# Half of the first down-projection with its tokens in the array, a later rms factor in the second MLP, single stores at the end

**Profiler page.** How to read it: one execution, slowest core, us unless ns; L and a number is a source line. 1 busy time by engine, 2 the same in 40 slices (tenths; PEclk the granted TensorE clock), 3 DMA queues, 4 the chain that set the end, 5 groups by cost and what they waited for, 6 DMA issues and landing times.

```text
span 329.3 us, 5920 instructions; the slowest of 8 cores (326.8 to 329.3 us)
## 1 busy us (share of the span) xinstructions
PE 322.8 (98%) x2628; PEld 315.4 (96%) x2628; DVE 70.9 (22%) x208; ACT 54.2 (16%) x157; POOL 6.1 (2%) x19
## 2 busy tenths in 40 slices
PE   8999999999999999999999999999999999999994
PEld 5898997999999999999999999999999999999994
DVE  1412794310111111101111111841121110010000
ACT  3324362011111111111111111412121110000000
POOL 1000300100000000000000000000000000000000
PEclk9999999999999999999999999999999999999999
DMA  6989999998999999999999999899999999800000
GB/s 197 287 259 274 344 255 339 337 132 206 341 342 303 345 334 337 356 333 347 340 335 289 269 257 263 248 275 285 288 290 297 287 300 278 284 3 16 18 0 18
DMA packets 15353, 84.87 MB, mean 258 GB/s; under 512 B 2288, under 2 KB 3712, under 8 KB 5728
## 3 DMA queue, kind: packets, MB, share of 16 engines
q1 hardware_dynamic: 15056, 84.10, 84.3%
q0 software_dynamic: 272, 0.39, 0.4%
HBM read 83.72 MB, written 0.93 MB: 257 GB/s over the span
## 4 chain that ended last, share of the span: by engine, by line
PE 96%; DMA 3%; DVE 0%; issue 0%; DVEq 0%
PE acc L386 90%; DMA w_raw<-in_stream 3%; PE acc L602 2%; PE acc L467 1%; PE acc L507 1%; PE acc L493 1%; PE acc L520 0%; PE acc L453 0%; PE acc L485 0%; PE acc L404 0%; PE acc L500 0%; DVE busy L1092 0%; DVE t_sb L1046 0%; DVE residual L1048 0%; PE acc L595 0%
## 5 line engine op out<-in xcount | busy, mean ns | idle before, releaser
L386 PEld LDWEIGHTS acc<-acts,w_raw 128*128 128x128 f32 x1312 | 161.0, 190 | 3.9 <-issue 1.6
L386 PE MATMUL acc<-acts,w_raw 128*128 128x147 f32 (+4 forms) x1312 | 164.4, 287 | 0.3 <-DMA w_raw<-in_stream 0.3
L386 PE MATMUL acc<-hidden,w_raw 128*128 128x147 f32 (+1 forms) x1024 | 121.9, 282 | 0.0
L386 PEld LDWEIGHTS acc<-hidden,w_raw 128*128 128x128 f32 x1024 | 121.7, 190 | 0.0
L1039 DVE TENSOR_SCALAR s_sb<-acc 128x294 f32<-128x294 f32 (+1 forms) x32 | 14.1, 448 | 88.7 <-PE acc L386 84.7
L846 ACT ACTIVATE hidden<-s_sb 128x294 f32<-128x294 f32 (+1 forms) x32 | 13.7, 436 | 97.0 <-DVE s_sb L1039 97.0
L1046 DVE TENSOR_TENSOR t_sb<-acc,rs 128x147 f32<-128x147 f32 (+1 forms) x16 | 4.9, 304 | 104.0 <-PE acc L386 104.0
L386 PE MATMUL acc<-mix,w_raw 128*128 128x147 f32 x128 | 16.2, 288 | 0.0
L386 PEld LDWEIGHTS acc<-mix,w_raw 128*128 128x128 f32 x128 | 16.1, 190 | 0.0
L673 ACT ACTIVATE acts<-residual,params 128x147 f32<-128x147 f32 (+2 forms) x20 | 7.8, 428 | 32.7 <-DVE residual L1012 18.2
L787 ACT ACTIVATE pool_h<-residual,params 128x4 f32<-128x4 f32 x8 | 2.4, 296 | 49.0 <-DVE residual L1048 49.0
(11 more groups left out here) (126 smaller groups left out, 101.5 us busy)
## 6 DMA issues: line engine op xcount, KB each, us to landing
w_raw<-in_stream SPq DMA_DIRECT2D x75, 1024.0 KB, 11.9
w_raw<-in_stream SPq DMA_DIRECT2D x8, 256.0 KB, 6.3
residual<-in_x_cols SPq DMA_DIRECT2D x4, 276.0 KB, 5.9
w_raw<-in_stream SPq DMA_DIRECT2D x2, 512.0 KB, 4.6
out_y_cols<-residual SPq DMA_DIRECT2D x4, 132.0 KB, 3.3
masks<-in_masks SPq DMA_DIRECT2D x1, 266.0 KB, 10.3
const<-in_const SPq DMA_DIRECT2D x1, 128.0 KB, 4.8
out_pool_new<-tail POOLq DMA_DIRECT2D x1, 76.0 KB, 6.2
```

Of the source, the lines that this page charges most:

```text
L386: ins_ = nc.tensor.matmul(acc[:, bank, c0:c0 + n], w, x, start=first, stop=last)
```

**Starting point.**

- time, median of 3 runs (lowest to highest): 330.1 us (329.96 to 330.37)
- profiled execution: time, span of the slowest core: 331.11 us, 329.3 us
- TensorE matmul busy: 322.8 us (98%)
- VectorE, ScalarE busy: 70.9 us (22%), 54.2 us (16%)
- share of the chain that ended last: TensorE, DMA: 96%, 3%
- HBM read, rate over the span: 83.72 MB, 257 GB/s

**Computes.**

```python
def rmsnorm(x, g):
    y = x * lax.rsqrt(jnp.mean(x * x, axis=-1, keepdims=True) + EPS)
    return y * g
def sqrelu_mlp(x, w_up, w_down):              # D_MODEL = 1024, D_FF = 4096, all float32
    return jnp.square(jax.nn.relu(x @ w_up)) @ w_down
# layer 0: x += [short gated conv | windowed attention] @ w_out;  x += sqrelu_mlp(rmsnorm(x), up0, down0)
# layer 1: x += pooling mixer(rmsnorm(x));                        x += sqrelu_mlp(rmsnorm(x), up1, down1)
```

**Modification.** The first four of the eight output tiles of the first down-projection are now made with the 128 own tokens as the stationary operand and 512 weight columns moving, in float32r, with hidden values and weights each split into a high and a low part and three matmuls for each of the 32 slices of the hidden axis. The last 19 of the 147 tokens of these four tiles are made in float32 by matmuls with 32 stationary columns, four of which write to four different strips of 32 partitions of one bank. ScalarE makes the high parts, VectorE the low parts. Eight transposes bring both results back to features by tokens. In the second MLP the rms factor is computed early and multiplied in as the up-projection's banks are read, so that the down-projection's banks are only added. Weight slots go from 12 to 10, filling matmuls at the start from 36 to 33, and the last two feature tiles of the output are stored one by one.

```diff
-F32, BF16 = mybir.dt.float32, mybir.dt.bfloat16
+F32, F32R, BF16 = mybir.dt.float32, mybir.dt.float32r, mybir.dt.bfloat16
...
-WARM_UPS = 36
+WARM_UPS = 33
...
+B_ROWS = B_DN0 + 16
...
-RAW_SLOTS = 12
+RAW_SLOTS = 10
+SPLITS = 4
+BATCH = 16
+LAST = 32
...
-PAIR_BANKS = UP_BANKS + [0, 2, 0, 4] + [0, 2, 4, 6] + UP_BANKS + [0, 2, 4, 0]
+UP1_BANKS = [0, 2, 4, 6] + [(2, 4, 0)[p % 3] for p in range(12)]
+PAIR_BANKS = UP_BANKS + [7, 7, 0, 4] + [0, 2, 4, 6] + UP1_BANKS + [2, 4, 0, 2]
...
-    def down(layer):
-        return [(f"down{layer}", k, d) for d in range(KC) for k in range(NFF)]
-    tiles += up(0) + down(0)
+    tiles += up(0)
+    tiles += [("down0", k, d) for k in range(NFF) for d in range(4)]
+    tiles += [("down0", k, d) for d in range(4, KC) for k in range(NFF)]
     tiles += [("pool", 2 * g + k, 2 * g + e) for g in range(4) for e in range(2) for k in range(2)]
-    tiles += up(1) + down(1)
+    tiles += up(1) + [("down1", k, d) for d in range(KC) for k in range(NFF)]
...
+        h_hi = place("h_hi", [P, NFF, P], F32R)
+        h_lo = place("h_lo", [P, NFF, P], F32R)
+        w_hi = place("w_hi", [P, SPLITS, 4 * P], F32R)
+        w_lo = place("w_lo", [P, SPLITS, 4 * P], F32R)
+        own_rows = place("own_rows", [P, 4 * P])
...
+        def splits_at(b):
+            k = 2 * (b - B_DN0) + (2 * SPLITS if b < B_DN0 else SPLITS)
+            return (k, k + 1) if 0 <= k < (SPLITS if b < B_DN0 else NFF) else ()
...
-            for half in range(4):
-                sp.wait_ge(y_ready, 2 * half + 2)
-                sp.dma_start(outs["y_cols"][:, 2 * half:2 * half + 2, :], xT[:, 2 * half:2 * half + 2, C_OWN:C_FAR])\
-                    .then_inc(y_stored, 16)
-            sp.wait_ge(y_stored, 64)
+            for k, n in ((0, 2), (2, 2), (4, 2), (6, 1), (7, 1)):
+                sp.wait_ge(y_ready, k + n)
+                sp.dma_start(outs["y_cols"][:, k:k + n, :], xT[:, k:k + n, C_OWN:C_FAR]).then_inc(y_stored, 16)
+            sp.wait_ge(y_stored, 80)
...
+            def rows_block(b):
+                for half in range(2):
+                    k = 2 * (b - B_DN0) + half
+                    own = acc[:, 7, :]
+                    if half == 0:
+                        pe.wait_ge(h_split, k // 2 + 1)
+                        pe.wait_ge(h_ready, k // 2 + 1)
+                    pe.wait_ge(w_split, k + 1)
+                    nc.tensor.matmul(own, h_hi[:, k, :], w_hi[:, k % SPLITS, :], start=k == 0, stop=False)
+                    nc.tensor.matmul(own, h_lo[:, k, :], w_hi[:, k % SPLITS, :], start=False, stop=False)
+                    nc.tensor.matmul(own, h_hi[:, k, :], w_lo[:, k % SPLITS, :], start=False, stop=k == NFF - 1)\
+                        .then_inc(half_used, 1)
+            def last_tokens(batch):
+                for k0 in range(BATCH * batch, BATCH * (batch + 1), 4):
+                    for g in range(4):
+                        k = k0 + g
+                        raw = raw_block(B_DN0 + k // 2)[:, 4 * P * (k % 2):4 * P * (k % 2 + 1)]
+                        ins_ = nc.tensor.matmul(acc[LAST * g:LAST * (g + 1), 6, :], hid[:, k, N_L0 - LAST:N_L0], raw,
+                                                start=k0 == 0, stop=k0 == NFF - 4)
+                ins_.then_inc(block_done, BATCH // 2)
+            def turn_rows():
+                pe.wait_ge(own_read, 1)
+                pe.wait_ge(last_read, 1)
+                for rows_, bank in ((own_rows, 2), (last_rows, 3)):
+                    for d in range(4):
+                        ins_ = nc.tensor.transpose(acc[:, bank, P * d:P * (d + 1)], rows_[:, P * d:P * (d + 1)], ident)
+                ins_.then_inc(rows_turned, 1)
...
+                elif b < B_ROWS:
+                    rows_block(b)
+                    if (b - B_DN0) % (BATCH // 2) == BATCH // 2 - 1:
+                        last_tokens((b - B_DN0) // (BATCH // 2))
...
-                    mean(1, 6, N_L0)
-                if b == B_UP1 + 30:
-                    mean(3, 6, N1)
+                    pe.wait_ge(relu_made, 14)
+                    mean(1, 0, N_L0)
+                if b == B_ROWS:
+                    turn_rows()
+                if b == B_UP1 + 7:
+                    pe.wait_ge(raw_read, 1)
+                    mean(3, 0, N1)
...
+                    if h0 == 0:
+                        nc.scalar.activation(h_hi[:, 2 * p:2 * p + 2, :], s_sb[:, p % 2, :, 0:P], ACT.Square).then_inc(h_high, 1)
...
+            def high_w(k):
+                b = B_DN0 + k // 2
+                c = b // CB
+                act.wait_ge(raw_in[c % RAW_SLOTS], 16 * (c // RAW_SLOTS + (c % RAW_SLOTS >= C_FIRST)))
+                if k >= SPLITS:
+                    act.wait_ge(half_used, k - SPLITS + 1)
+                nc.scalar.activation(w_hi[:, k % SPLITS, :], raw_block(b)[:, 4 * P * (k % 2):4 * P * (k % 2 + 1)], ACT.Copy)\
+                    .then_inc(w_high, 1)
+            def read_own_rows():
+                act.wait_ge(block_done, B_ROWS)
+                nc.scalar.activation(own_rows[:, :], acc[:, 7, :], ACT.Copy).then_inc(own_read, 1)
             for b in range(B_UP0, BLOCKS):
                 if B_UP0 <= b < B_DN0:
                     square_hidden(b, B_UP0, 0, N_L0)
+                for k in splits_at(b):
+                    high_w(k)
+                if b == B_ROWS - 1:
+                    read_own_rows()
+                if b == B_ROWS:
+                    for d in range(4):
+                        down0_after(d)
+                        keep_tail(d)
...
+                if b == B_UP1:
+                    norm(3, 0, N1, -0.5, rs)
...
-                if b == B_DN1:
-                    norm(3, 6, N1, -1.0, rs2)
+                        nc.scalar.activation(mix[:, 2 * g:2 * g + 2, 0:N1], xT[:, 2 * g:2 * g + 2, C_OWN:C_FAR], ACT.Square)\
+                            .then_inc(sq_made[3], 1)
...
+            def low_hidden(p):
+                dve.wait_ge(h_high, p + 1)
+                dve.wait_ge(h_ready, p + 1)
+                nc.vector.tensor_tensor(h_lo[:, 2 * p:2 * p + 2, :], hid[:, 2 * p:2 * p + 2, 0:P],
+                                        h_hi[:, 2 * p:2 * p + 2, :].bitcast(F32), ALU.subtract).then_inc(h_split, 1)
+            def low_w(k):
+                b = B_DN0 + k // 2
+                dve.wait_ge(w_high, k + 1)
+                nc.vector.tensor_tensor(w_lo[:, k % SPLITS, :], raw_block(b)[:, 4 * P * (k % 2):4 * P * (k % 2 + 1)],
+                                        w_hi[:, k % SPLITS, :].bitcast(F32), ALU.subtract).then_inc(w_split, 1)
+            def read_last_rows():
+                dve.wait_ge(block_done, B_ROWS)
+                nc.vector.tensor_copy(last_rows[:, :], acc[:, 6, :]).then_inc(last_read, 1)
+            def add_rows():
+                dve.wait_ge(rows_turned, 1)
+                own = rs2[:, 0:P].unsqueeze(1).to_broadcast([P, 4, P])
+                last = rs2[:, P:N_L0].unsqueeze(1).to_broadcast([P, 4, N_L0 - P])
+                parts = acc[:, 3, :].rearrange("p (d g n) -> p d n g", d=4, g=4)[:, :, LAST - (N_L0 - P):LAST, :]
+                nc.vector.tensor_tensor(t_rows[:, :, 0:P], acc[:, 2, :].rearrange("p (d n) -> p d n", d=4), own, ALU.mult)
+                then(nc.vector.tensor_reduce(t_rows[:, :, P:N_L0], parts, AX_X, ALU.add))
+                nc.vector.tensor_tensor(t_rows[:, :, P:N_L0], t_rows[:, :, P:N_L0], last, ALU.mult).then_inc(down_read, 4)
+                dve.wait_ge(down_read, 4)
+                x = xT[:, 0:4, C_PRE:C_FAR]
+                nc.vector.tensor_tensor(x, x, t_rows[:, :, :], ALU.add).then_inc(x_new[2], 4)
+                dve.wait_ge(x_new[2], 4)
+            def add_squares():
+                q = mix[:, :, 0:N1]
+                for g in range(1, 4):
+                    dve.wait_ge(sq_made[3], g + 1)
+                    then(nc.vector.tensor_tensor(q[:, 0:2, :], q[:, 0:2, :], q[:, 2 * g:2 * g + 2, :], ALU.add))
+                nc.vector.tensor_tensor(sums[:, 0, 0:N1], q[:, 0, :], q[:, 1, :], ALU.add).then_inc(sums_ready[3], 1)
+            def scaled_reads(b):
+                scale = rs[:, 0:N1].unsqueeze(1).to_broadcast([P, 2, N1])
+                for p in up_pairs(b, B_UP1):
+                    s = s_sb[:, p % 2, :, 0:N1]
+                    dve.wait_ge(block_done, b + 1)
+                    if p == 2:
+                        dve.wait_ge(rs_ready[3], 1)
+                        for q in range(2):
+                            dve.wait_ge(raw_read, q + 1)
+                            t = s_sb[:, q, :, 0:N1]
+                            nc.vector.tensor_tensor(t, t, scale, ALU.mult).then_inc(relu_made, 1)
+                    dve.wait_ge(h_ready, NFF // 2 + p - 1)
+                    out = pair_out(PAIR_BANKS[PAIR_UP1 + p], N1)
+                    if p < 2:
+                        nc.vector.tensor_scalar(s, out, 0.0, None, ALU.max).then_inc(raw_read, 1)
+                    else:
```

(79 more changed lines are left out.)

**After the run.** Change in run time: -0.8%.

The changed kernel takes 327.58 us (327.28 to 328.13, 5 runs) against 330.1 us (329.81 to 330.37, 5 runs): a ratio of 0.992, 95% interval 0.9908 to 0.9932, or 2.5 us.

What follows compares the result with a forecast made beforehand. TensorE was taken to bound the kernel at the change. Savings of 2.3 us in the rebuilt half, 0.33 and 0.1 us at the end and 0.3 us of filling summed to 3.0 us: 327.1 us, 8 in 10 between 325.0 and 330.0 us.

Steps and rivals of the forecast that it cites:

- TensorE bounds the stage, and the new half is shorter: First down-projection: TensorE is busy through all 64.3 us; the rebuilt half falls from 32.0 to 29.7 us.
- 2.3 us saved: Rebuilt half of the first down-projection: 29.7 us on TensorE in place of 32.0 us.
- A float32r matmul at a quarter of float32's time per column, 0.22 us: Rebuilt half: float32r assumed to stream four times as fast as float32, so 96 matmuls of 512 columns take 20.9 us.
- The way to the slower side: Rebuilt half: float32r at half the assumed gain, 0.44 us a matmul, kernel ends at about 348 us; slower had chance 0.15.
- Last tokens in four strips at once, 7.6 us: Rebuilt half, last tokens: 32 float32 matmuls overlap in strips, four taking 0.85 to 1.05 us, 7.6 us for all.
- Eight transposes, 1.2 us: Rebuilt half: eight transposes add about 1.2 us, an estimate from 128 columns.
- The splits of the weights do not bind: Rebuilt half: splits about 0.6 us on ScalarE, 0.7 on VectorE, beside 0.65 on TensorE; buffers and pauses cover the difference.
- The weight stream keeps up: Rebuilt half: the stream must give about 290 GB/s, less than the 307 it gave before.
- The second MLP's early factor stays hidden: Second MLP: computing its rms factor early should stay hidden; no time was counted for it.
- The end, 0.43 us: Kernel end: one VectorE operation of 0.33 us leaves the path, and a smaller last store may save 0.1 us.
- Three filling matmuls fewer, 0.3 us: Kernel start: three filling matmuls are at most 0.58 us; 0.3 us counted, since the first weights may then bind.

**Why the prediction was right in its sum and wrong in its terms.**

The main cause of the measured 2.5 us: two separate gains on the path of the slowest core. The half of the first down-projection with tokens standing saves TensorE 1.24 us (alone it took the kernel to a ratio of 0.996, 1.3 us). The end of the kernel is shorter by one VectorE operation and a smaller last store (alone: 0.9951, 1.6 us). The prediction of 327.1 us was close by luck: it put too much on the first gain and on the filling matmuls, and too little on the second.

- **TensorE bounds the stage, and the new half is shorter: right. 2.3 us saved: mis-sized, it measured 1.24 us.** The forecast was 29.7 us for the new half, the trace shows 30.7 to 30.9 us. Its three terms:
  - *A float32r matmul at a quarter of float32's time per column, 0.22 us*: 0.227 us, over 96 matmuls 0.9 us more than forecast. The way to the slower side, float32r at half the assumed gain (0.44 us), did not come. Whether the last 4% are the type's own or come from engines working beside it was not tried.
  - *Last tokens in four strips at once, 7.6 us*: 7.1 us, 3.57 us for 16 matmuls from the first start to the next block. That is 0.22 us each against 0.87 us one by one, so the strips run fully side by side. The Trainium skill, TensorEngine Tiling (Array Packing), section Theoretical Speedup, promises up to 4 times for 32 columns; by 0.87 over 0.22, the trace agrees with 3.9.
  - *Eight transposes, 1.2 us*: 0.87 us on the chain. The estimate did not follow from the 1.7 ns a column of the stage before, by which 8 times 128 columns are 1.7 us.
- **The splits of the weights do not bind: wrong at the start of the stage.** As rates they hold: an operation takes 0.63 us on ScalarE and 0.69 us on VectorE, where 14 in a row took 9.37 us, 0.67 us each, and a slice takes 0.68 us on TensorE; four slices are prepared ahead. But the first 16 slices took 11.63 us where 16 times 0.68 are 10.9. The prediction compared rates and left out what stands in ScalarE's queue when the stage begins: the last hidden pair's two squares (0.85 us) and the rms factor's two operations (0.7 us). With the latter two moved to the end of the stage, the stretch from the first up-projection to the pooling mixer fell from 147.23 to 146.9 us on every core. That is 0.32 us of the 0.7 us; that the squares cost the rest was not tried.
- **The weight stream keeps up: right.** TensorE waited for no weights here (its one wait for them, 0.4 us, comes at 17 us, long before this stage), though the forecast need of 290 GB/s was not met from window to window: 179 GB/s in the first 16 slices, then nothing for 3.65 us. The loads ahead carried it, also with 10 slots instead of 12.
- **The second MLP's early factor stays hidden: right.** From the pooling mixer to the last matmul it is 120.67 us in both kernels.
- **The end, 0.43 us: mis-sized, it measured 1.05 us on the median core and 2.3 us on the two last ones.** The VectorE operation with its hand-over gave 0.40 us in the traces, near the forecast of 0.33. Whole times neither show nor exclude it: the changed kernel with only the pairs put back has a ratio of 0.9956 (0.9944 to 0.9969), the kernel with the token-standing half alone, which also has the two operations at the end, 0.996 (0.9948 to 0.9973). The store was forecast at 0.1 us: from the issue of the last store to the end it was 2.48 to 3.92 us with two tiles in it and is 2.00 to 2.06 us with one. With only the pairs put back, it was 2.49 to 3.82 us and the ratio 0.9956 instead of 0.992. This term made up for what the others lacked, and nothing in the forecast pointed to it. The Trainium skill, DMA: Bandwidth & Descriptors, section on the anatomy of one DMA, fits a DMA on another path than this one with about 2.0 us fixed and its bytes at 436 GB/s on top. An estimate by it is 2.2 us for one tile and 2.3 us for two. Here a last store of one tile landed 1.6 to 1.7 us after its issue and one of two tiles 2.1 to 3.6 us after it, so the traces do not agree, and the measurement decides.
- **Three filling matmuls fewer, 0.3 us: no gain was shown.** The slowest core reached the first up-projection at 55.52 us before and 55.53 us after. This is the list of TensorE's waits on the slowest core after (us in total, times, longest us; L658 is the filling, L405 the products with weights):

```profile
PE acc L658 <- DVE busy L1243: 1.5, 1, 1.5
PE acc L405 <- ACT acts L737: 0.8, 1, 0.8
PE acc L405 <- DMA w_raw<-in_stream: 0.4, 1, 0.4
```

The filling ends, and TensorE then waits 0.8 us for the first activations, which wait for their input. On the slowest core before, the list had no such wait, but three of the eight cores had it in that trace too (0.2 to 1.1 us), and three have it after (0.5 to 0.8 us): on such cores the input sets the start, not the filling. No kernel was run with the filling changed alone; kernels with 36 and with 33 overlap in their starts (medians over the cores of 55.2 to 55.4 and 54.9 to 55.4 us), so what it is worth stays open.

**What to carry to other kernels.**

A comparison of rates says whether a stage can run, not when it starts: look at what stands in the helper engines' queues when the first prepared buffers run out. At the end of a kernel the last store is on the path from its issue to the end of the span (2.0 us here with one tile, up to 3.9 us with two), and the core on which it takes longest sets the time: a smaller last piece was worth 1.2 us here. For gains below half a per cent, cut the chain at points that both kernels share; such a stretch repeats to 0.03 us from core to core, where whole times spread by 1 us from execution to execution.

**What the runs showed of the hardware.**

A last store of 132 KB does not just take longer than one of 66 KB, it scatters: over three kernels and all their cores the span ended 2.44 to 3.92 us after its issue, with the smaller one, over three kernels, 1.95 to 2.14 us. From issue to landing it is 2.1 to 2.8 us on 20 of these 24 cores and 3.4 to 3.6 us on the other four, which are cores 6 and 7 in two of the three traces; the smaller one took 1.6 to 1.7 us on all 24. In one execution its packets were over 1.6 us after the issue both on a core where it landed after 2.1 us and on one where it landed after 3.4 us; why the landing comes so late on some was not settled. A float32r matmul of 128 stationary by 512 moving columns steps at 0.227 us with its 0.19 us weight load hidden (granted clock 1.00), 3.8 times as fast as float32 by the 1.7 ns a column of the down-projection before.
